# Attention sample maxima of the A heads taken from rounded keys, as paired 64-row products

**Profile.** The page is one execution under the profiler, slowest core; times in us unless marked ns, Lnnn a source line. Parts: engine busy times, 40 slices in busy tenths (PEclk is TensorE's granted clock), DMA queues, the critical chain, the costliest instruction groups (busy, mean ns, idle before and its releaser), DMA issues. The chain is left out here.

```text
span 2259.2 us, 29209 instructions
## 1 busy us (share of the span) xinstructions
PE 2053.9 (91%) x10801; PEld 1440.5 (64%) x10801; DVE 1391.6 (62%) x2320; ACT 867.4 (38%) x1804; POOL 942.3 (42%) x498
## 2 busy tenths in 40 slices
PE   3899999879999999979938999998799999999798
PEld 1688988645555555538717889886455555555386
DVE  1777200496788788877508772004967887888774
ACT  1532311533555555442115223115345555554421
POOL 0311210134888788840003113102358887887400
PEclk8999999988999999989969999999899999999899
DMA  7332321100001111023374323211101101110343
GB/s 282 130 108 73 89 77 54 36 24 26 19 18 26 27 20 20 15 104 120 107 272 131 112 73 91 79 46 36 42 11 20 20 21 27 20 20 14 112 119 105
DMA packets 188759, 154.99 MB, mean 69 GB/s; under 512 B 125181, under 2 KB 152257, under 8 KB 186561
## 3 DMA queue, kind: packets, MB, share of 16 engines
q1 hardware_dynamic: 185424, 152.56, 22.3%
q10 hardware_dynamic: 3184, 0.47, 0.1%
HBM read 114.58 MB, written 38.42 MB: 68 GB/s over the span
## 5 line engine op out<-in xcount | busy, mean ns | idle before, releaser
L1188 POOL TENSOR_TENSOR prob_sums<-prob_sums,probs 128x1024 f32<-128x1024 f32 x246 | 586.4, 2384 | 72.2 <-ACT probs L1353 43.8
L1353 ACT ACTIVATE probs<-scores 128x512 f32<-128x512 f32 x672 | 360.8, 604 | 374.5 <-PE scores L1246 158.6
L567 POOL TENSOR_TENSOR w_lo<-w_stage,w_hi 128x512 fp32r<-128x512 f32 (+2 forms) x112 | 132.2, 1211 | 758.9 <-ACT w_hi L477 758.8
L1404 DVE TENSOR_REDUCE neg_max_parts<-work 128x1 f32<-128x512 f32 (+1 forms) x640 | 395.9, 684 | 67.4 <-PE work L1226 62.0
L418 PE MATMUL z_acc<-w_hi,h_hi 128*128 128x512 f32 (+1 forms) x640 | 238.5, 373 | 13.1 <-DVE h_lo L586 10.8
L418 PE MATMUL z_acc<-w_lo,h_hi 128*128 128x512 f32 (+1 forms) x640 | 235.6, 368 | 0.0
L418 PE MATMUL z_acc<-w_hi,h_lo 128*128 128x512 f32 (+1 forms) x640 | 235.4, 368 | 0.0
L675 DVE SCALAR_TENSOR_TENSOR oc<-h_tr,oc 128x512 f32<-128x512 f32 x10 | 6.4, 692 | 331.1 <-ACT oc L525 331.1
L418 PE MATMUL z_acc<-h_hi,w_hi 128*128 128x512 f32 (+1 forms) x480 | 173.3, 361 | 0.0
L418 PE MATMUL z_acc<-h_hi,w_lo 128*128 128x512 f32 (+1 forms) x480 | 172.4, 359 | 0.0
L418 PE MATMUL z_acc<-h_lo,w_hi 128*128 128x512 f32 (+1 forms) x480 | 172.1, 359 | 0.0
(11 more groups left out here) (239 smaller groups left out, 3687.3 us busy)
## 6 DMA issues: line engine op xcount, KB each, us to landing
w_stage<-in_w_in SPq DMA_DIRECT2D x80, 256.0 KB, 3.0
mod_w<-in_w_mod SPq DMA_DIRECT2D x16, 1024.0 KB, 14.6
z_scratch<-z_out SPq DMA_DIRECT2D x60, 256.0 KB, 2.0
cv<-u_scratch SPq DMA_DIRECT2D x20, 512.0 KB, 6.3
mod_w<-in_w_mod SPq DMA_DIRECT2D x16, 512.0 KB, 21.1
u_scratch<-z_out SPq DMA_DIRECT2D x32, 256.0 KB, 2.0
out_y_sample<-y_tiles SPq DMA_DIRECT2D x16, 512.0 KB, 5.1
q_rawA<-z_scratch SPq DMA_DIRECT2D x16, 320.0 KB, 4.2
```

The source lines that it names most:

```text
L567: pool.tensor_tensor(w_lo[:, n % RING, 0:cols], stage[:, n % STAGES, 0:cols], w_hi[:, n % RING, 0:cols].bitcast(F32), ALU.subtract).then_i ...
L1188: ins = pool.tensor_tensor(a, a, pr[:, n % NPB, :], ALU.add)
L1353: act.activation(pr[:, n % NPB, c * NB:(c + 1) * NB], sc[m % SCORE_BANKS][:, :], ACT.Exp, scale=SCALE[u]).then_inc(s["a_exp"], 1)
L1404: dve.tensor_reduce(dst, src, AX_X, ALU.max, negate=True).then_inc(s["a_wkdve"], 1)
```

**Timings so far.**

| what | value |
|---|---|
| measured, median of 3 | 2262.05 us (2258.22 to 2262.11) |
| profiled execution, its span | 2259.2 us |
| TensorE matmul busy | 2053.9 us, 91% |
| VectorE busy | 1391.6 us, 62% |
| ScalarE busy | 867.4 us, 38% |
| GpSimd busy | 942.3 us, 42% |
| GpSimd adds of exponentials (L1188, L1185) | 586.4 + 76.4 us |
| VectorE maxima of the banks (L1404) | 395.9 us |

**Reference program.**

```python
def gqa_attention(q, k, v):
    scale = q.shape[-1] ** -0.5

    def attend(qb):
        s = jnp.einsum('bkgqd,bksd->bkgqs', qb, k).astype(jnp.float32) * scale
        p = jax.nn.softmax(s, axis=-1).astype(v.dtype)
        return jnp.einsum('bkgqs,bksd->bkgqd', p, v)

    return sweep_query_blocks(attend, q)
...
    o_a = gqa_attention(a_q.reshape(bsz, A_KV_HEADS, A_GROUP, l, HEAD_DIM), a_k_all, a_v_all)
```

**Modification.** The 16 sample score products of an A head that serve the maxima contract only 64 rows now: the rounded queries with the rounded keys, without the keys' rest. The first half of the 512-key pairs uses array rows 0 to 63; the second half uses rows 64 to 127, from a third copy of the rounded keys (kTA3) that ScalarE writes into partitions 64 to 127 whenever an A head has new keys. The slots are regrouped so that both halves of a query tile stand in one slot, for A and B units alike. The 10 products with the last 256 keys and the prompts keep 128 rows. A scratch tile of VectorE (csq) now lies in a part of another tensor that is not yet written.

```diff
@@ -960,7 +960,7 @@
 SCORE_BANKS, WORK_BANKS = 3, 4
 CHUNKS = 2 * KT_S + 1
 PROMPT_USE = PREP_MAX
-SLOTS = (((0, 2), (2, 2), (4, 2)), ((6, 2), (8, 3), (11, 2)), ((13, 2), (15, 3), (18, 2)), ((20, 2), (22, 3), (25, 2)))
+SLOTS = (((0, 2), (2, 2), (4, 2)), ((6, 2), (8, 2), (10, 2)), ((12, 4), (16, 2), (18, 2)), ((20, 2), (22, 3), (25, 2)))
 
 
 QK_W = {"A": HEAD_DIM, "B": B_QK}
@@ -1067,6 +1067,8 @@
 
         kT = {u: sb(f"kT{u}", [P, KEYS], F32R) for u in (A, B)}
         kT2 = sb("kTA2", [P, KEYS], F32R)
+
+        kT3 = sb("kTA3", [P, KEYS], F32R)
         qT = {u: sb(f"qT{u}", [P, TOK], F32R) for u in (A, B)}
         qT2 = {u: sb(f"qT2{u}", [P, TOK], F32R) for u in (A, B)}
         pr = sb("probs", [P, NPB, DEC_SEQ])
@@ -1074,7 +1076,7 @@
         nmx = sb("neg_max_parts", [P, T, 3])
         rs = sb("recip_sums", [P, NB])
         rsp = sb("recip_prompt", [P, P])
-        csq = sb("c_squares", [P, 2, C_HEADS * C_DV])
+        csq = mid["oa"][:, A_HEADS * HEAD_DIM // P - 1, 0:2 * C_HEADS * C_DV].rearrange("p (t c) -> p t c", t=2)
         stats = sb("c_stats", [P, 3, T, C_HEADS])
         sc = [ctx.enter_context(nc.psum_tensor(f"scores{i}", [P, NB], F32)) for i in range(SCORE_BANKS)]
         ob = ctx.enter_context(nc.psum_tensor("att_out", [P, NB], F32))
@@ -1215,15 +1217,19 @@
                         mm = pe.matmul(bank[:, (t - 4 * g) * P:(t - 4 * g + 1) * P], src[:, t, :], per["ident_r"][:, :],
                                        start=True, stop=True)
                 else:
-                    m, rows = i - PREP_MAX, P if u == A else 3 * B_QK
+                    m, rows = i - PREP_MAX, slice(0, P if u == A else 3 * B_QK)
+                    keys = kT[u]
                     if m < 2 * TS:
                         parts = [(m // 2, (m % 2) * NB, NB)]
+                        if u == A:
+                            rows = slice((m % 2) * HEAD_DIM, (m % 2 + 1) * HEAD_DIM)
+                            keys = kT3 if m % 2 else kT[u]
                     else:
                         q0 = 2 * (m - 2 * TS)
                         keys0 = 2 * NB if q0 < TS else KT_S * P
                         parts = [(q0, keys0, SEQ), (q0 + 1, keys0, SEQ)]
                     for x, (t, k0, n) in enumerate(parts):
-                        mm = pe.matmul(bank[:, x * SEQ:x * SEQ + n], qT[u][0:rows, tile_rows(t)], kT[u][0:rows, k0:k0 + n],
+                        mm = pe.matmul(bank[:, x * SEQ:x * SEQ + n], qT[u][rows, tile_rows(t)], keys[rows, k0:k0 + n],
                                        start=True, stop=True)
                 mm.then_inc(s["a_work"], 1)
 
@@ -1333,6 +1339,7 @@
                     cols = slice(i * NB, (i + 1) * NB)
                     ins = act.copy(kT[u][:, cols], bank[:, :])
                     if u == A:
+                        act.copy(kT3[HEAD_DIM:, cols], bank[0:HEAD_DIM, :])
                         ins = act.copy(kT2[0:HEAD_DIM, cols], bank[0:HEAD_DIM, :])
                 else:
                     g = i - PREP_LAST
```

**After the run.** New time over old: 1.0038, so close to no change.

| | before | after |
|---|---|---|
| median of 6 runs | 2261.24 us | 2269.39 us |
| range | 2258.22 to 2262.53 | 2267.6 to 2274.95 |
| ratio, 95% interval | | 1.0038 (1.0026 to 1.0049) |
| span of the profiled execution | 2259.2 us | 2273.0 us |

The change costs 8.2 us. The execution that was profiled after the change is the longest of its six (2274.95 us), so it shows somewhat more than the median does.

What follows compares the result with a forecast made beforehand. The prediction took GpSimd's adds to close the B units, hiding TensorE's saving there. Nothing gained plus third-copy costs of 0.4 and 0.8 us a layer made +2.4 us over two layers; it forecast 2264.5 us, range 2253 to 2275 us.

Steps and rivals of the forecast that it cites:

- Most likely case: Whole kernel: 2264.5 us, within 0.2% of before, chance 0.50; slower had 0.32 and faster 0.18.
- The term of nothing for the B units: B units, where A heads are prepared: no time gained, because GpSimd's nine adds still take 22.8 us.
- the terms for the copy, 2.4 us in all: ScalarE's third key copy, two sets a layer: +0.4 and +0.8 us a layer, +2.4 us over two layers.
- The copies delay exponentials by up to 1.8 us, partly given back, +0.8 us a layer.: Later key set of each layer: three more ScalarE copies hold back exponentials GpSimd awaits, estimated +0.8 us a layer.
- Partly given back by TensorE.: At the later key set: TensorE returns part of the exponentials' delay of up to 1.8 us; no separate size given.
- One set stands mostly beside VectorE's work, +0.4 us a layer.: Before a layer's first unit: three more ScalarE copies run mostly beside VectorE's work, estimated +0.4 us a layer.
- The B units gain nothing.: B units: TensorE's net gain of 0.2 to 1.8 us falls off the path, as GpSimd's adds close the unit.
- a net saving of 0.2 to 1.8 us a head: TensorE in B units: eight pairs save 1.8 us a head if halves overlap fully, less the array shape changes.
- the price of the shape changes, estimated at up to 0.1 us a change: TensorE in B units: each change of array shape costs up to 0.1 us, twice a pair.
- If the halves don't overlap, 2278 us.: TensorE's 64-row pairs: without overlap, 16 x 1 us of shape changes gives 2278 us; no chance of its own.
- The strongest way to the faster side: B units end with TensorE, keeping about 1 us for each of 16 heads: 2248 us; faster overall had chance 0.18.

**Why the time came out higher than the likeliest case: the copy was sized too small.**

- **Main cause.** The slowdown of 8.2 us (2261.24 to 2269.39 us, ratio 1.0038) is ScalarE's third copy of the rounded keys. The kernel before with this copy added, which nothing read, took 2269.41 us against 2260.78 us; with the pairs kept and the copy left out the kernel took 2261.43 us, a ratio of 1.0001. The scratch tile was moved in both, so it isn't the cause.
- **Most likely case: about 2264.5 us, within 0.2%, slower the second most likely.** The time came out at 2269.39 us, inside the range of 2253 to 2275 us but 0.38% slower. It lies there by the width of the range: neither the sum (2264.5 us) nor a priced rival (2248 and 2278 us) leads to it. The term of nothing for the B units came out in the time; the terms for the copy, 2.4 us in all, were mis-sized, and measured 8.4 us.
- **"The copies delay exponentials by up to 1.8 us, partly given back, +0.8 us a layer."** This is the step that failed. The forecast named the right place, the B unit that prepares new keys (the stretch in which a B head is computed and the next A head is made ready), but took the loss as the copies' own length, less something given back. Measured with the copy alone, the unit grew by 3.5 us in each layer (28.30 to 31.84 us in the first, from row sums to row sums). In the first layer 2.1 us are longer waits of TensorE, which needs ScalarE twice there: to free a scores bank (2.08 us idle, 0.66 before) and to free a work bank of transposed keys (1.11 us, 0.41 before). Another 1.4 us came behind the waits, at the lower clock: the granted clock was 0.70 over the 4.8 us after them, where the kernel before kept 1.00. In the profiled execution of the whole change the stretch was worse, 0.50 over 5.3 us, and the unit lost 5.3 us from first add to first add; in the second layer 4.0 us.
- **"Partly given back by TensorE."** Nothing came back. Behind the waits TensorE had no slack to make them good: in the kernel before it was busy for 21.90 of the last 21.90 us of this unit. And the pairs made the unit no shorter even without the copy (28.6 us against 28.3 us).
- **"One set stands mostly beside VectorE's work, +0.4 us a layer."** Right in kind, but sized too small, by half (0.7 and 0.9 us in the two layers): from the first key transpose to the first add of the layer it was 26.33 us before and 27.01 us after in the first layer, 26.13 and 27.05 us in the second, since the three sets of copies now end after VectorE's query copies. With the copy alone it was 26.98 and 26.89 us. There, 2 x 3.5 us for the later set and 0.65 + 0.76 us for the first make 8.4 us, and 8.5 us is what the spans of the profiled executions with and without the copy differ by (2267.7 and 2259.2 us). The stretches before, between and after the attention blocks moved as well, by +1.4, -0.9 and -0.4 us, which cancels in this pair of executions; in the longer execution of the whole change they make up 2.4 of its 13.8 us.
- **"The B units gain nothing."** Right: 26.94 us before and 26.92 us after from first add to first add. The reason was only half right. The forecast said that GpSimd's adds hide a net saving of 0.2 to 1.8 us a head. With the adds cut short, so that TensorE ends the unit, it took 26.47 us with pairs and 26.48 us without (from row sums to row sums, mean of twelve units), and the whole kernel was no shorter with pairs than without (2260.80 and 2259.48 us). There was hardly a saving to hide: the price of the shape changes, estimated at up to 0.1 us a change, was 0.2 us, and a pair between full-array products saves 0.23 us and pays 0.4 us against two full products that also pay about 0.1 us behind the value products.
- **"If the halves don't overlap, 2278 us."** They do overlap: a 64-row pair behind another pair cost 0.24 us, as much as one full product, but entering and leaving the 64-row shape cost 0.2 us more each. (The 2278 us also left the copies' 2.4 us out.) The Trainium skill says on its page "TensorEngine Tiling (Array Packing)", section "Key Properties", that different tiles can run in parallel, but that changing the tiling mode drains TensorE. The trace agrees with both.
- **The strongest way to the faster side**, B units that end with TensorE and keep 1 us of each head's saving (2248 us), needed both a TensorE that ends the unit and a saving. The first was nearly so: with GpSimd's adds cut short the unit was only 0.2 us shorter. The second was missing.

**What to carry to other kernels.**

Before packing small products in pairs, count the changes of array shape, not the products: here a pair among full-array products saved 0.23 us and lost as much or more to the changes, while the second of two pairs in a row cost 0.24 us. Ask what the packing needs elsewhere: the extra copy of an operand, done for only two sets of keys a layer, cost 8.2 us, because it stood ahead of work that TensorE was waiting for. A short delay on an engine that holds two kinds of banks is paid by each wait for them, and again by the clock if TensorE idles long enough for it to fall.

**What the runs showed of the hardware.**

- The granted clock fell to its lower level (0.50, 1.2 GHz) when TensorE stood idle for 2.07 us, worked for 1.1 us and stood idle for 1.11 us again (profiled execution of the change). It was still 1.00 after the first wait (738.0 to 738.5 us) and 0.50 before the second had ended (from 739.0 us). With idle times of 0.66 and 0.41 us in the same place it stayed at 1.00. Under equal idle times the clock didn't stay low equally long: the 8 value products behind them took 3.66 and 2.71 us in the two layers of the changed kernel and 2.49 and 2.47 us with the copy alone, against 1.9 us at the full clock. Why the lengths differ stays open.
- ScalarE's copies from partitions 0 to 63 into partitions 64 to 127 don't overlap with their neighbours as the others do. Copies of about 0.6 us began 0.46 to 0.48 us apart before; those into and right behind the upper partitions begin 0.58 to 0.63 us apart, so that a bank took 1.70 us (733.50 to 735.20) instead of 0.94 us (731.03 to 731.97), 0.76 us more for a copy of 0.58 us. The Trainium skill, page "ScalarE: Activation LUTs", section "What ACT_TABLE_LOAD costs", states that back-to-back ACTIVATEs overlap by about 93 ns. The ordinary copies, which the trace calls CAST, overlap by 100 to 160 ns here, and the copies into the upper partitions not at all. Why the upper partitions differ was not tried.
- GpSimd's adds of 128x1024 took 2.38 us each, but nine of them 22.8 us, and halving eight of them shortened a B unit by only 0.2 us: TensorE, which waited for only 0.3 and 0.2 us in it, was level with GpSimd, and an engine that is busy without a gap need not be the only one that sets the end.
